# The rounds of a gated delta rule in another order, inside a hybrid decoder step on eight cores

## What was changed

- In a round TensorE turns k of the next head (`gram_turned`), makes the corner product c21, and then the gram; before, the gram and the fill of slot pb stood between pb and c21, and the fill of slot cb behind c21. Slots pb and cb become one slot of the same pace. ScalarE writes c21 out right behind its squares, ahead of its square roots and of the fill.
- In round -1 the gram of head 0 comes first, before any fill.
- For heads 1 to 7 the q and gate tiles are projected ahead of k and v; q gets a third buffer. The weight loads, the high and the low parts follow that order.
- A tanh is planned only when the mix before it is done; a mix of 1024 columns is cut into two halves of 512, which count as one unit of room each; the decay differences are made in two slots in place of three, without a wait between them.
- Round 6 takes seven gate tiles (before: six), with the first two loaded a round earlier; round 7 takes one gate tile, the B tile and the first x tile of the SSD stage. Taps, tanh and mixes of these two tiles go into round 7 and into the slots `REST` behind it.

```diff
@@ -239,7 +239,8 @@
-        assert T + 7 * P <= ST_N * OW
+        qT.append(overlay("q2", "yb", T + 7 * P, OWN))
+        assert T + 8 * P <= ST_N * OW
...
@@ -410,12 +411,12 @@
-        G_SLOTS = ["ty", "p", "xc", "yt", "pb", "cb", "vn0", "su0"] + [f"{n}{c}" for c in range(1, NC) for n in ("ks", "vn", "su")]
+        G_SLOTS = ["ty", "p", "xc", "yt", "pb", "vn0", "su0"] + [f"{n}{c}" for c in range(1, NC) for n in ("ks", "vn", "su")]
         SLOT_N = len(G_SLOTS)
-        G_PACE = {"ty": 10, "p": 5, "xc": 5, "yt": 10, "pb": 25, "cb": 12}
+        G_PACE = {"ty": 10, "p": 5, "xc": 5, "yt": 10, "pb": 37}
         SCAN_PACE = 10
-        DVE_ROOM = {"ty": 1, "p": 0, "xc": 2, "yt": 3, "pb": 2, "cb": 2, "vn": 2, "ks": 1, "su": 1}
-        DIFF_AT, EXP_AT = ("vn3", "vn4", "vn5"), ("su5", "su6", "su7")
+        DVE_ROOM = {"ty": 1, "p": 0, "xc": 2, "yt": 3, "pb": 1, "vn": 2, "ks": 1, "su": 1}
+        DIFF_AT, EXP_AT = ("vn3", "vn5"), ("su5", "su6", "su7")
         SPLIT_COST, OWN_COST = 32, 15
...
@@ -431,11 +432,18 @@
         def gdn_units(h):
-            return [f"k{h}_{n}" for n in range(NG)] + [f"v{h}_{n}" for n in range(NG)] + [f"q{h}", f"gg{h}"]
+
+            split = [f"k{h}_{n}" for n in range(NG)] + [f"v{h}_{n}" for n in range(NG)]
+            own = [f"q{h}", f"gg{h}"]
+            return own + split if h else split + own
...
         G_WORK = {it: gdn_units(it + 2) for it in range(-1, GH_N - 2)}
-        G_WORK[GH_N - 2], G_WORK[GH_N - 1] = GATES[:6], GATES[6:] + [f"B0_{n}" for n in range(NG)]
+        G_WORK[GH_N - 2] = GATES[:7]
+        G_WORK[GH_N - 1] = GATES[7:] + [f"{t}0_{n}" for t in ("B", "xa") for n in range(NG)]
+        G_WORK[GH_N] = []
+        EARLY = 2 * NG
+        REST = [f"e{i}" for i in range(6)]
...
@@ -471,22 +481,23 @@
             tanh_at, taps_at, mix_at = {}, {}, {}
-            order = [(it, slot) for it in ROUNDS for slot in G_SLOTS]
+            order = [(it, slot) for it in ROUNDS for slot in G_SLOTS] + [(GH_N, slot) for slot in REST]
             begun = {u: i for i, at_ in enumerate(order) for u in begun_in(*at_)}
...
                 tanh_at[at_], taps_at[at_], mix_at[at_] = [], [], []
-                room = DVE_ROOM[at_[1].rstrip("0123456789")] if at_[1] not in DIFF_AT else 0
-                if tiles and tiles[0][1] < i:
+                slot = at_[1].rstrip("0123456789")
+                room = 9 if at_[1] in REST else 0 if at_[1] in DIFF_AT else DVE_ROOM[slot]
+                if tiles and tiles[0][1] < i and not mixes:
                     u = tiles.pop(0)[0]
                     tanh_at[at_].append(u)
-                    mixes.append((u, i))
-                if mixes and mixes[0][1] < i and room:
-                    u = mixes.pop(0)[0]
-                    mix_at[at_].append(u)
-                    room -= 2 if "_" in u else 1
+                    mixes = [(u, part, i) for part in range(2 if "_" in u else 1)]
+                while mixes and mixes[0][2] < i and room > 0:
+                    u, part, _ = mixes.pop(0)
+                    mix_at[at_].append((u, part))
+                    room -= 1
                 while taps and taps[0][2] < i and (room > 0 or taps[0][1] is None or until.get(taps[0][0], i + 1) <= i):
...
@@ -689,12 +702,16 @@
-            def gram(a):
+            def gram_turned(a):
...
+
+            def gram(a):
+
+                k_ = kT[a % 3]
...
@@ -703,8 +720,11 @@
+                if not own:
+                    gram_turned(0)
+                    gram(0)
...
-                    k_, v_, q_, kd_ = kT[h % 3], vT[h % 2], qT[h % 2], kd[h % 2]
+                    k_, v_, q_, kd_ = kT[h % 3], vT[h % 2], qT[h % 3], kd[h % 2]
...
@@ -743,15 +763,16 @@
                                   Y[HALF:P, c * P + HALF:(c + 1) * P], start=True, stop=True) for c in range(NC)))
-                if h + 1 < GH_N:
-                    gram(h + 1)
-                fill(it, "pb")
+                if own and h + 1 < GH_N:
+                    gram_turned(h + 1)
                 if own:
...
                                   p21[:, c * HALF:(c + 1) * HALF], start=True, stop=True) for c in range(NC)))
-                fill(it, "cb")
+                if own and h + 1 < GH_N:
+                    gram(h + 1)
+                fill(it, "pb")
                 for c in range(NC):
...
@@ -1103,8 +1124,9 @@
-                if n == 0 and split_no[u[:-2]]:
-                    high_part(split_no[u[:-2]] + 1)
+                w = split_no.get(u[:-2])
+                if w and n == (1 if w % 2 and w < 2 * GH_N + 2 else 0):
+                    high_part(w + 1)
...
@@ -1236,6 +1258,9 @@
+
+            def gram_root(a):
+
...
@@ -1244,6 +1269,9 @@
+                if not own:
+                    gram(0)
+                    gram_root(0)
...
@@ -1261,16 +1289,17 @@
                     move(f"pb.{h}", p21, lambda bk: bk[0:HALF, :])
-                if h + 1 < GH_N:
+                if own and h + 1 < GH_N:
                     gram(h + 1)
-                if it >= 1:
-                    row_root(h - 1)
-                fill(it, "pb")
                 if own:
...
                             bk[0:HALF, :].rearrange("p (c i) -> p c i", c=NC), -1.0).then_inc(done(f"c21.{h}"), 1)
-                fill(it, "cb")
+                if own and h + 1 < GH_N:
+                    gram_root(h + 1)
+                if it >= 1:
+                    row_root(h - 1)
+                fill(it, "pb")
                 for c in range(NC):
...
@@ -1486,6 +1517,13 @@
+                if part is not None and n == T:
+                    to = slice(part * 512, (part + 1) * 512)
+                    ins = dve.scalar_tensor_tensor(out=dst[:, to], in0=tnh_[:, to], scalar=1.0, in1=src[:, to], op0=ALU.add,
+                                                   op1=ALU.mult)
+                    if part:
+                        ins.then_inc(mixed, 1)
+                    return
...
@@ -1581,18 +1619,17 @@
                     dve.wait_ge(gbr_loaded, 16 * h + 16)
-                    do(dve.tensor_copy(egq[h % 2], gbr[:, PRE:T]))
-                if part < 2:
-                    for c in range(4 * part, 4 * part + 4):
-                        do(dve.tensor_scalar(cols(dec1, c), cols(gbr, c), gc[:, c:c + 1], 0.0, ALU.subtract, ALU.max))
-                else:
-
-                    dve.tensor_scalar(dec2[h % 3], egq[h % 2], gc[:, NC - 1:NC], 0.0, ALU.subtract, ALU.min).then_inc(dec_diff, 1)
+                    dve.tensor_copy(egq[h % 2], gbr[:, PRE:T])
+                    dve.tensor_scalar(dec2[h % 3], gbr[:, PRE:T], gc[:, NC - 1:NC], 0.0, ALU.subtract, ALU.min)
+                for c in range(4 * part, 4 * part + 4):
+                    ins = dve.tensor_scalar(cols(dec1, c), cols(gbr, c), gc[:, c:c + 1], 0.0, ALU.subtract, ALU.max)
+                if part == 1:
+                    ins.then_inc(dec_diff, 1)
...
             dve.wait_ge(tables_ready, 1)
-            for part in range(3):
+            for part in range(2):
                 decays(0, part)
...
@@ -1617,15 +1654,18 @@
-                for u in MIX_AT[it, slot]:
-                    mix(u, tnh)
+                for u, part in MIX_AT[it, slot]:
+                    mix(u, tnh, part)
                 for u, r in TAPS_AT[it, slot]:
...
                 beta, bege, dko = (ghv[:, r, a, :] for r in range(1, 4))
-                dve.wait_ge(ksum_ready, 2 * a + 2)
+                for j in range(2):
+                    dve.wait_ge(ksum_ready, 2 * a + 1 + j)
+                    bk = four(look(dve, f"tk{j}.{a}"))
+                    give(f"tk{j}.{a}", dve.tensor_tensor(half(kd[a % 2], j), bk, spread(dko[:, 4 * j:4 * j + 4]), ALU.mult))
                 do(dve.tensor_scalar(krec, ksum, EPS, None, ALU.add))
...
@@ -1642,9 +1682,6 @@
                     dve.sem_inc(am_ready, 1)
-                for j in range(2):
-                    bk = four(look(dve, f"tk{j}.{a}"))
-                    give(f"tk{j}.{a}", dve.tensor_tensor(half(kd[a % 2], j), bk, spread(dko[:, 4 * j:4 * j + 4]), ALU.mult))
                 turned(f"k{a}", kroot)
...
@@ -1654,6 +1691,8 @@
+                else:
+                    gram(0)
...
@@ -1672,17 +1711,14 @@
                     dve.wait_ge(dec_exp, 2 * h + 2)
-                    dve.tensor_tensor(qg, qT[h % 2], egq[h % 2], ALU.mult).then_inc(qg_ready, 1)
+                    dve.tensor_tensor(qg, qT[h % 3], egq[h % 2], ALU.mult).then_inc(qg_ready, 1)
                 fill(it, "xc")
                 fill(it, "yt")
-                if h + 1 < GH_N:
+                if own and h + 1 < GH_N:
                     gram(h + 1)
-                fill(it, "pb")
                 if it >= 1:
                     rows_scaled(h - 1)
-                fill(it, "cb")
-                if it >= 1:
-                    rows_back(h - 1)
+                fill(it, "pb")
                 for c in range(NC):
...
@@ -1692,6 +1728,8 @@
+                    if c == 0 and it >= 1:
+                        rows_back(h - 1)
...
@@ -2057,18 +2097,18 @@
```

(82 more changed lines are left out.)

## The program it belongs to

```python
# reference, cut: chunked gated delta rule per head (L = 1024 rows, 8 heads, 128 x 128 state)
proj = rmsnorm(x, g_mix) @ w_in                      # 1024 columns in; q, k, v, gates, z, x/B/C, ...
q, k, v = silu(causal_dwconv(qkv))                   # four taps, then x * sigmoid(x)
q = l2norm(q) * dk ** -0.5; k = l2norm(k)
A = where(strict, (k * beta) @ k.T * decay, 0)       # the "gram" of a chunk
u, w = triangular_solve(A + I, [v * beta, k * beta * exp(gc)])
def step(S, inp):                                    # chunk after chunk
    v_new = u_i - w_i @ S
    o_i = qg_i @ S + aqk_i @ v_new
    S = S * dch_i + kd_i.T @ v_new
o_a = rmsnorm(o) * silu(gdn_gate)
# then: the SSD scan over xs, B, C (8 groups), the merge by two gates, out projection,
# cross attention on 256 memory rows, and a squared-ReLU MLP; all in f32
```

## Where the time went without the edit

| what | value |
|---|---|
| time, median of 3 runs | 1314.45 us (1304.89 to 1315.31) |
| the profiled execution, its own time | 1310.87 us |
| span of its slowest core (core 7) | 1309.2 us (all cores 1296.6 to 1309.2) |
| mean granted TensorE clock of the cores | 0.954 to 0.959 of full speed |
| TensorE busy, matmul | 1182.9 us, 90% |
| VectorE, ScalarE, GpSimd busy | 625.2, 424.1, 192.7 us |
| TensorE's share of the chain that ended last | 72% |

### Its profile

One profiled execution on the slowest core, in us unless ns is written; L12 is line 12 of the kernel. 1 busy time (PEld: TensorE's weight loads), 2 busy tenths in 40 slices (PEclk: granted clock), 3 DMA queues, 4 the chain that ended last, 5 costly groups with the idle time before them and its releaser, 6 DMA issues.

```text
span 1309.2 us, 21188 instructions; the slowest of 8 cores (1296.6 to 1309.2 us)
## 1 busy us (share of the span) xinstructions
PE 1182.9 (90%) x8437; PEld 1137.7 (87%) x8437; DVE 625.2 (48%) x1315; ACT 424.1 (32%) x984; POOL 192.7 (15%) x331
## 2 busy tenths in 40 slices
PE   3898799989899877697999999999989999989998
PEld 3688788979889877686999999999978889989997
DVE  2467465766657553224657658658651241131101
ACT  5534333344343423023343443442442200122101
POOL 2135042130322312002102102102100000000000
PEclk9899898999989989798999999999989989989999
DMA  7222421420332233405231231231228458949993
GB/s 188 71 50 54 123 62 36 116 69 25 79 102 53 53 99 86 146 1 163 65 97 33 69 101 33 69 101 38 68 84 267 146 166 255 283 145 264 267 288 124
DMA packets 187701, 148.64 MB, mean 114 GB/s; under 512 B 23842, under 2 KB 183915, under 8 KB 187461
## 3 DMA queue, kind: packets, MB, share of 16 engines
q1 hardware_dynamic: 187604, 147.29, 39.4%
HBM read 137.93 MB, written 9.40 MB: 113 GB/s over the span
## 4 chain that ended last, share of the span: by engine, by line
PE 72%; DVE 9%; DMA 9%; ACT 6%; SPq 2%; issue 2%; POOL 1%; DVEq 0%; ACTq 0%; POOLq 0%
PE psum L559 9%; PE psum L561 9%; PE psum L560 9%; PE psum L943 9%; PE psum L1017 4%; PE psum L579 4%; PE psum L728 3%; PE psum L855 2%; DMA pair<-in_w_in 2%; PE psum L824 2%; PE psum L594 2%; DMA slab<-in_w_in 2%; PE psum L861 2%; DVE arena L1587 2%; DVE arena L1640 1%
## 5 line engine op out<-in xcount | busy, mean ns | idle before, releaser
L559 PE MATMUL psum<-xh,wh 128*128 128x346 f32 x960 | 333.7, 348 | 10.3 <-POOL wl L2001 7.0
L560 PE MATMUL psum<-xl,wh 128*128 128x346 f32 x960 | 313.2, 326 | 0.0
L561 PE MATMUL psum<-xh,wl 128*128 128x346 f32 x960 | 313.0, 326 | 0.0
L559 PEld LDWEIGHTS psum<-xh,wh 128*128 128x128 f32 x960 | 186.0, 194 | 12.6 <-POOL wl L2001 7.5
L1473 DVE SCALAR_TENSOR_TENSOR arena<-psum,ct,arena 128x342 f32<-128x342 f32 (+2 forms) x261 | 142.4, 549 | 111.7 <-ACT arena L1104 104.0
L560 PEld LDWEIGHTS psum<-xl,wh 128*128 128x128 f32 x960 | 185.9, 194 | 0.4
L561 PEld LDWEIGHTS psum<-xh,wl 128*128 128x128 f32 x960 | 185.2, 193 | 0.0
L2001 POOL TENSOR_TENSOR wl<-slab,wh 128x1024 fp32r<-128x1024 f32 x40 | 95.2, 2382 | 566.1 <-ACT wh L1088 566.0
L1104 ACT ACTIVATE arena<-psum,ct 128x342 f32<-128x342 f32 (+2 forms) x136 | 82.8, 610 | 119.5 <-PE psum L561 118.1
L1081 ACT ACTIVATE arena<-psum 128x128 f32<-128x128 f32 (+8 forms) x158 | 65.8, 432 | 149.8 <-PE psum L769 73.4
L943 PE MATMUL psum<-arena,pair 128*128 128x129 f32 x896 | 104.0, 278 | 2.1 <-DMA pair<-in_w_cq 1.2
(11 more groups left out here) (363 smaller groups left out, 1631.1 us busy)
## 6 DMA issues: line engine op xcount, KB each, us to landing
pair<-in_w_in SPq DMA_DIRECT2D x28, 1024.0 KB, 7.6
slab<-in_w_in SPq DMA_DIRECT2D x40, 512.0 KB, 4.1
pair<-in_w_ff_up SPq DMA_DIRECT2D x16, 1024.0 KB, 10.6
pair<-in_w_ff_down SPq DMA_DIRECT2D x16, 1024.0 KB, 14.1
pair<-in_w_ssm_up SPq DMA_DIRECT2D x8, 1024.0 KB, 6.7
arena<-in_x_rows SPq DMA_DIRECT2D x2, 2048.0 KB, 13.7
arena<-d_gc SPq DMA_DIRECT2D x8, 512.0 KB, 6.3
d_low<-arena SPq DMA_DIRECT2D x8, 512.0 KB, 3.5
```

The lines of the kernel that those rows point to most:

```text
L559: pe.matmul(out, w_hi, x_hi, start=(k == 0), stop=False)
L560: pe.matmul(out, w_hi, x_lo, start=False, stop=False)
L561: mm = pe.matmul(out, w_lo, x_hi, start=False, stop=(k == KT - 1))
```

## Timing with the edit

The kernel now needs 1.4% less time.

The changed kernel takes 1294.5 us (median of four runs, 1289.1 to 1297.7) against 1314.5 us before (median of three, 1304.9 to 1315.3): 0.9863 of it, 95% interval 0.9824 to 0.9902, so about 18 us or 1.4% faster.

What follows compares the result with a forecast made beforehand. It took TensorE as the limit in an ordinary round, busy 50.8 of 56 us. Its terms, 21 + 9 + 12 + 8 + 4 + 3 - 12, gave 45 us saved, to about 1269 us, between 1247 and 1294.

Steps and rivals of the forecast that it cites:

- new waits, at the head of a round: Head of a round: short q and gate steps leave less work between dependent products, and v mixes fall there; 12 us lost.
- The wait for the corner product: First scan product, seven rounds: corner product written out ahead of root, tanh and fill; about 21 us of waits gone.
- The clock: Ordinary rounds of 56 us at clock 0.97: 1 to 2 us a round come back, some 9 us in all.
- The wait for the state: TensorE's 12.4 us of waits for the state: 3 us of them gained.
- The gates: Rounds 6 and 7, 21.4 us of waits for gate weights: 8 us of waits and 4 us of clock gained.
- The low part: Low part of the x tile, now made inside round 7: 7 us and some clock, 8 us in all.
- The first inverse: 8.5 us for the first inverse: the earlier gram gives 4 us of it.

## Review

### Why the prediction was right in direction and wrong in size

**The main cause.** The change is worth about 50 us, and one load in the wrong place of the queue takes 29 to 36 of them (by the profiled spans and by the medians). In the changed order the weights of the next k tile are loaded behind the inverse of the blocks, that is behind a store and a load that waits for it; the kernel before loaded them ahead of it. ScalarE, which takes its work in one order, comes to the high part of these weights (its share of the split weight) before they have landed: it stood 40.3 us for them over seven loads, 29.5 of it at the ends of rounds 0 to 5. The copy of the new rows that the scan's state product needs is behind that on ScalarE, so TensorE idled 22.6 us in twelve waits, up to 5.8 us at once, and its mean clock in rounds 1 to 5 lay between 0.94 and 1.00. With that one load issued ahead of the inverse the kernel took 1258.9 us in place of 1294.5, TensorE's wait fell to 1.2 us, and rounds 1 to 5 took 49.5 to 49.8 us each, at a clock of 1.00, in place of 53.0 to 57.8.

**Where the prediction put the cost.** It allowed 12 us for new waits, at the head of a round, where q and gate steps leave less work between dependent products. There was next to nothing there: in rounds 1 to 5 the head had no wait over 0.2 us. The cost came at the end of the round, 22.6 us of waits and 29 to 36 us with the lost clock, from the order of loads, which the prediction looked at only for the gates. This is the step that failed: it followed the loads to TensorE, but not to the engine that converts the weights first. Its 1269 us are 10 us above the kernel without that wait. That they come so near is in part luck, since the other terms missed in both directions, as the next paragraphs show.

**The wait for the corner product** (21.1 us before): it did go, as predicted. But the reason given, that the corner product moves ahead of the gram and the fill, is not what was needed for it. With the load of the k weights ahead and the corner product put back into its old place the time was the same, 1258.9 us, with no such wait. With the planning of the tanh undone on top of that the kernel took 1289.8 us, ScalarE's wait for VectorE's mixes rose from 5.7 to 22.6 us in rounds 1 to 5, and TensorE's wait for the corner product was 24.8 us. So with the old corner order it is the plan that keeps ScalarE free: no tanh is put on its list while the mix ahead of it is still to come. Whether the new corner order would do the same without the plan was not tried. The corner product moved alone, in the kernel before, brought 13.7 us; 13.6 us of waits came up instead at three later products, 5.9 for ScalarE and 7.7 for VectorE. So the corner order helped where ScalarE was late, and was worth nothing where it was not.

**The clock** (9 us predicted over the rounds, from 0.97 in one of them): that clock comes back where waits go was right, but the size depends on the other waits. The clock of rounds 1 to 5 was 0.94 to 0.97 before, 0.94 to 1.00 in the changed kernel, and 1.00 in all five only when the new wait was gone too. In round 5 of the changed kernel the same pair of matmuls took 0.38 us ahead of the 5.8 us gap and 0.80 us behind it. The Trainium skill has it ("TensorE: Matmul & The Clock Gate", What's actually happening) that the clock has two levels, 1.2 and 2.4 GHz. The doubled time agrees.

**The wait for the state** (12.4 us): 3 us predicted, 12.2 us gained. This term was too small. The corner order and the plan of the tanh did not do it: with both undone the wait stayed at 0.2 us. Which of the shorter decay steps, the half mixes or the other order of the tiles did it was not tried.

**The gates** (21.4 us, of which 8, and 4 us of clock, were to go): 3.4 us went, the clock of round 6 moved from 0.85 to 0.86, and round 6 with a seventh gate tile became 2.2 us longer. The prediction named the cause, two slots and loads behind the inverse, and sized it too small: one gate waited 11.2 us. With that gate's load put ahead of the inverse the waits fell by 5.1 us and round 6 from 71.7 to 66.7 us, but 3.6 us came back as a wait for VectorE behind round 7, and the time, 1294.4 us, showed no difference.

**The low part** (7.0 us of waits, 8 us predicted with the clock) went. It lay behind round 7, and that stretch became 14.1 us shorter in all, an x tile of it having moved into round 7, which took 48.0 us against 47.9; how the 14.1 us divide was not tried. **The first inverse** gave 2.6 of the 4 us predicted (8.5 to 5.9 us); in the other runs with this order its longest wait was 5.5 to 7.6 us.

### What to carry to other kernels

When the order of tiles is changed, follow each weight load to every engine that touches it before TensorE does, and ask what stands behind that engine's wait: a load that is in time for the matmul can be too late for the conversion, and hold a copy on the critical path. Issue such a load ahead of any round trip in the same queue that does not depend on it. And when a wait disappears under a change of several parts, put one part back before crediting it: here the part that the prediction credited could be put back at no cost, and undoing the plan of another operation on the same engine as well cost 31 us.

### What the runs showed of the hardware that was not expected

Idle time of TensorE cost a third to two thirds as much again: 21.4 us of waits removed by moving one load took 28.7 us off the span of the profiled execution, and 32 to 36 us off the time (by the ratios to the kernel before, and by the medians). TensorE's busy time for the same 8437 matmuls fell by 10.8 us with it (1179.7 to 1168.9), and the mean granted clock of rounds 1 to 5 rose from 0.94 to 1.00 up to a steady 1.00. The length of the waits alone did not tell the clock: in the changed kernel round 4 kept 1.00 with 3.3 us of waits for ScalarE's copy, while rounds 2 and 3 were at 0.96 and 0.97 with 3.0 and 2.2 us.
